# Four edits around the first stage and the routing of a decoder layer: identity transposes, a load in three parts, another issuer, another order of products

**Profile.** How to read it: one execution, slowest core, us unless ns; L and a number is a source line. 1 busy time by engine, 2 the same in 40 slices (tenths; PEclk the granted TensorE clock), 3 DMA queues, 4 the chain that set the end, 5 groups by cost and what they waited for, 6 DMA issues and landing times.

```text
span 606.8 us, 7103 instructions
## 1 busy us (share of the span) xinstructions
PE 578.4 (95%) x2410; PEld 239.6 (39%) x2410; DVE 144.5 (24%) x359; ACT 127.8 (21%) x333; POOL 91.9 (15%) x91
## 2 busy tenths in 40 slices
PE   7999999899999999899999998999999998888997
PEld 3454455733333333334343343333343433332445
DVE  1054863611211111111122110211111121111242
ACT  2029465412012020202021123012020202020031
POOL 2224321221011010101010110011010101000420
PEclk9999999989999999989999999999999999999999
DMA  8999967879999999979999999999999999999801
GB/s 346 302 241 371 419 238 300 312 279 422 420 418 422 421 422 419 423 302 424 421 421 420 419 422 420 416 420 421 419 423 419 422 421 421 419 422 421 339 17 52
DMA packets 37807, 225.68 MB, mean 372 GB/s; under 512 B 5673, under 2 KB 8305, under 8 KB 13212
## 3 DMA queue, kind: packets, MB, share of 16 engines
q1 hardware_dynamic: 32416, 218.90, 88.6%
q10 hardware_dynamic: 2812, 4.34, 2.4%
q0 software_dynamic: 2560, 2.19, 1.3%
HBM read 229.21 MB, written 2.19 MB: 381 GB/s over the span
## 4 chain that ended last, share of the span: by engine, by line
PE 72%; DMA 23%; DVE 2%; ACT 1%; issue 1%; POOL 1%; SPq 0%; DVEq 0%; POOLq 0%; ACTq 0%
PE bank L811 27%; PE bank L825 14%; DMA pg_space<-in_w_exp_down 9%; DMA ring<-in_w_exp_gate 8%; PE bank L845 7%; PE bank L558 6%; PE bank L918 5%; DMA ring<-in_w_exp_down 4%; PE bank L650 4%; PE bank L794 2%; PE bank L750 1%; PE bank L838 1%; PE bank L617 1%; DMA ring<-in_w_in 1%; PE bank L603 1%
## 5 line engine op out<-in xcount | busy, mean ns | idle before, releaser
L811 PE MATMUL bank<-ring,wo_space 128*64 128x512 f32 x640 | 147.4, 607 | 11.1 <-DMA ring<-in_w_exp_gate 7.7
L811 PEld LDWEIGHTS bank<-ring,wo_space 128*64 128x64 f32 x640 | 48.3, 140 | 105.9 <-issue 105.3
L1505 DVE TENSOR_TENSOR xs<-xs,bank 128x512 f32<-128x512 f32 x64 | 43.9, 688 | 141.8 <-PE bank L845 141.8
L845 PE MATMUL bank<-wo_space 128*128 128x512 f32 x128 | 67.2, 630 | 0.0
L495 POOL TENSOR_TENSOR wo_space<-zero 128x1024 f32<-128x1024 f32 x14 | 26.4, 1887 | 244.7 <-PE bank L794 244.7
L825 PE MATMUL bank<-pg_space,wo_space 128*64 128x512 f32 x256 | 57.1, 595 | 1.4 <-issue 0.8
L811 PE MATMUL bank<-wo_space 128*64 128x512 f32 x128 | 58.4, 599 | 0.0
L825 PE MATMUL bank<-ring,wo_space 128*64 128x512 f32 x256 | 56.9, 595 | 0.3 <-DMA ring<-in_w_exp_down 0.3
L558 PE MATMUL bank<-ring,xo_space 128*128 128x512 f32 x96 | 44.4, 614 | 0.4 <-DMA ring<-in_w_in 0.4
L1113 ACT ACTIVATE wo_space<-bank 128x512 f32<-128x512 f32 x16 | 9.6, 597 | 165.4 <-PE bank L811 165.4
L1115 ACT COPY wo_space<-bank 128x512 f32<-128x512 f32 x16 | 9.4, 587 | 146.7 <-PE bank L838 146.7
(11 more groups left out here) (202 smaller groups left out, 513.9 us busy)
## 6 DMA issues: line engine op xcount, KB each, us to landing
ring<-in_w_exp_gate SPq DMA_DIRECT2D x48, 1024.0 KB, 16.6
ring<-in_w_exp_up SPq DMA_DIRECT2D x32, 1024.0 KB, 18.4
ring<-in_w_exp_down SPq DMA_DIRECT2D x32, 1024.0 KB, 22.4
pg_space<-in_w_exp_down SPq DMA_DIRECT2D x32, 1024.0 KB, 26.5
spare<-in_w_exp_gate SPq DMA_DIRECT2D x8, 1024.0 KB, 21.6
qn_space<-in_w_exp_up SPq DMA_DIRECT2D x8, 1024.0 KB, 24.4
wo_space<-in_w_exp_up SPq DMA_DIRECT2D x8, 1024.0 KB, 20.4
wo_space<-in_w_exp_gate SPq DMA_DIRECT2D x8, 1024.0 KB, 19.9
```

The lines of the kernel that those rows point to most:

```text
L811: mm = pe.matmul(bank[e * SLOTS:(e + 1) * SLOTS, 2 + part, :], xTe[:, 4 * half + k, e * SLOTS:(e + 1) * SLOTS], w[e][:, k, :], start=(half ...
L845: pe.matmul(bank[:, 4 * j + n, :], swT[:, j * P:(j + 1) * P], y_sb[:, n * 512:(n + 1) * 512], start=True, stop=True).then_inc(mix_mm, 1)
L1505: V.tensor_tensor(xn, xn, bank[:, 4 * j + n, :], ALU.add).then_inc(mix_added, 1)
```

**Timings so far.**

| what | before |
|---|---|
| median of three runs | 608.7 us (606.95 to 608.87) |
| the profiled execution: its time, its span | 608.52 us, 606.8 us |
| TensorE busy | 578.4 us (95%) |
| chain that ended last, by engine | PE 72%, DMA 23% |
| DMA rate in the slices of 15.2 us from 0 to 137 us | 346 302 241 371 419 238 300 312 279 GB/s |
| DMA rate in the 28 slices from 137 to 561 us | 416 to 424 GB/s in 27 of them, 302 GB/s in the one from 258 us |
| DMA rate in the last three slices | 339 17 52 GB/s |

**Task.**

```python
def reference(x, p, ...):
    h = rms_norm(x, attn_norm[i])
    qa, ka, va, qb, kb, vb = jnp.split(h @ w_in[i], SPLITS, axis=-1)      # w_in: 1024 x 1536
    ...                                                                   # norms of q and k per head
    o_a = swa_attention(qa, ka, va, swa_sinks[i], swa_tbl)                # 8 heads, window 128
    o_b = moba_attention(qb, kb, vb, moba_tbl)                            # 8 heads, causal
    mix = jnp.concatenate([rms_norm(o_a, ...), rms_norm(o_b, ...)], axis=-1)
    x = x + mix @ w_out[i]                                                # w_out: 1024 x 1024
    hf = rms_norm(x, ffn_norm[i]).reshape(B * S, D)
    # top-1 of 4 groups, top-2 of its 8 experts; 32 experts of (1024 x 512, 1024 x 512, 512 x 1024)
    x = x + hier_moe(hf, ...)
    gate = jax.nn.sigmoid(rms_norm(x, ple_norm[i]) @ w_ple_gate[i])
    x = x + gate * rms_norm(p[i] @ w_ple_proj[i], ple_out_norm[i])
    return x
```

**Patch.** Ten transposes of the identity into an unused part of PSUM stand at the head of TensorE's program, and five more at each of two places in the routing. The first chunk of w_in is loaded as three DMAs of 512 columns with a semaphore each, and the first three products wait for one each. The two halves of w_out that ScalarE issued are issued by GpSimd. In the routing, both gathers of the second block come ahead of the row product, and the product of the counts moves behind it. GpSimd clears the second half of the slots when the row numbers have been taken, no longer when the gather is done.

```diff
@@ sync
-                sp.dma_start(w_in_sb[:, k, :], t["w_in"][0, k * P:(k + 1) * P, :]).then_inc(win_in[k], 16)
+                if k:
+                    sp.dma_start(w_in_sb[:, k, :], t["w_in"][0, k * P:(k + 1) * P, :]).then_inc(win_in[k], 16)
+                else:
+                    for n in range(NQKV):
+                        sp.dma_start(w_in_sb[:, 0, n * 512:(n + 1) * 512],
+                                     t["w_in"][0, 0:P, n * 512:(n + 1) * 512]).then_inc(first_win_in[n], 16)
@@ gpsimd
             small(table_rows, table[:, :, :], table_out)
+            pool.wait_ge(bias_in, 16)
+            for g in range(2):
+                small(*w_out_half(g, 1), wout_in[2 * g + 1])
...
-                pool.wait_ge(gather_mm, 2)
+                pool.wait_ge(row_ready, 1)
                 pool.memset(x_slots[:, 0:512], 0.0).then_inc(rows_clear, 1)
@@ tensor
-            pe.wait_ge(consts, 6)
-            pe.wait_ge(pool_chain, 3)
+            pe.wait_ge(pool_chain, 2)
+            for n in range(WARM):                          # WARM = 10
+                pe.transpose(bank[:, 0, (n % 4) * P:(n % 4 + 1) * P], ident[:, :], ident[:, :])
             pe.wait_ge(attn_in, 16)
...
                         pe.wait_ge(xt_ready, k // 4 + 1)
-                        pe.wait_ge(win_in[k], 16)
+                        if k:
+                            pe.wait_ge(win_in[k], 16)
                     for n in range(NQKV):
+                        if j == 0 and k == 0:
+                            pe.wait_ge(first_win_in[n], 16)
...
             qkv(0, range(1))
             x_transposes(1)
+            pe.wait_ge(consts, 6)
+            pe.wait_ge(pool_chain, 3)
...
             p_transposes()
+            keep_busy(5)                                   # five identity transposes into bank 2
             pe.wait_ge(member_ready, 2)
             pe.matmul(bank[:, 7, 0:E], before[:, :], member[:, 1, :], start=False, stop=True).then_inc(rank_mm, 1)
-            for j in range(NT):
-                mm = pe.matmul(bank[:, 4, 0:E], ones[:, :], member[:, j, :], start=(j == 0), stop=(j == NT - 1))
-            mm.then_inc(rank_mm, 1)
+            keep_busy(5)
             pe.wait_ge(sel_ready, 1)
             pe.wait_ge(h_ready, 4)
             gather_first(1, 0)
+            gather_first(1, 1)
             for j in range(NT):
                 mm = pe.matmul(bank[:, 3, 128:129], sel[:, j, 2:4, :].rearrange("p e s -> p (e s)"), token[:, j:j + 1],
                                start=(j == 0), stop=(j == NT - 1))
             mm.then_inc(row_mm, 1)
-            gather_first(1, 1)
+            for j in range(NT):
+                mm = pe.matmul(bank[:, 4, 0:E], ones[:, :], member[:, j, :], start=(j == 0), stop=(j == NT - 1))
+            mm.then_inc(rank_mm, 1)
@@ scalar
             actv.dma_start(bias, toeplitz).then_inc(bias_in, 16)
-            actv.wait_ge(bias_in, 16)
-            for g in range(2):
-                actv.dma_start(*w_out_half(g, 1)).then_inc(wout_in[2 * g + 1], 16)
```

More of the change, by code:

```diff
@@ L73, in build_program @@
     PLE_TURN = 4
+    WARM = 10
     BY_USE = range(RING)
@@ L200, in build_program @@
         win_in = [sem(f"win_in{k}") for k in range(KD)]
+        first_win_in = [sem(f"first_win_in{n}") for n in range(NQKV)]
         wout_in = [sem(f"wout_in{k}") for k in range(4)]
@@ L774, in _, with keep_busy @@
             p_transposes()
+            def keep_busy(n):
+                for at in range(n):
+                    pe.transpose(bank[:, 2, at % 4 * P:(at % 4 + 1) * P], ident[:, :], ident[:, :])
+            keep_busy(5)
             pe.wait_ge(member_ready, 2)
             pe.matmul(bank[:, 7, 0:E], before[:, :], member[:, 1, :], start=False, stop=True).then_inc(rank_mm, 1)
-            for j in range(NT):
-                mm = pe.matmul(bank[:, 4, 0:E], ones[:, :], member[:, j, :], start=(j == 0), stop=(j == NT - 1))
-            mm.then_inc(rank_mm, 1)
+            keep_busy(5)
             pe.wait_ge(sel_ready, 1)
```

**Outcome.** The edit hardly moved the run time (-0.37%).

The change took 605.96 us, the median of 15 runs (604.16 to 606.65). The kernel before, run beside it, took 607.78 us, also of 15 runs (605.98 to 608.9). The ratio is 0.9963 with a 95% interval of 0.9951 to 0.9975, so the kernel is faster by 0.25 to 0.49%. That is 1.8 us by the medians. The forecast was 604.7 us, a gain of 4.0 us. Run again beside two other kernels, the change took 605.14 us against 608.21 us, ratio 0.9952 (0.9929 to 0.9976).

The account below looks back on a forecast made before the run. TensorE's w_in products bound the first 40 us; from about 130 us the expert-weight stream, startable once TensorE has read the first slots. 608.7 - 1.6 (front) - 2.4 (routing) = 604.7 us, range 602.6 to 607.3.

Parts of the forecast that it names:

- 1.6 from the first stage: Front, products with w_in: TensorE made fast early, load in columns and w_out halves by GpSimd together gain 1.6 us.
- 2.4 from the routing: Routing, 118 to 126 us: of 3.4 us lost to the lowered clock, transposes in TensorE's waits return 2.4 us net.
- TensorE's arrival at the first expert slots sets the end: Expert weights, from about 130 us: the stream starts only when TensorE has read the first slots, so earlier arrival moves the end.
- the half clock in the routing can be held off: Routing, 118 to 126 us: ten transposes fit TensorE's waits; if they hold the clock, most of 3.4 us returns.
- the new order of products is nearly neutral: Routing, second block: the order only swaps the 0.65 us row product and the 1.92 us gather.
- The count product moved onto the path: Routing: the count product goes from a wait to the path and costs 0.3 us.
- ten identity transposes at the head make TensorE fast: Front: ten transposes while x is on its way speed the first six w_in instructions, 1.7 us at most.
- w_in did arrive fast enough: Front: w_in arrives faster than TensorE uses it, so the gain there passes on.
- the load in columns saves 0.1 to 0.3 us: Front: removes most of the 0.44 us wait for w_in, input transposes limit next; 0.1 to 0.3 us.
- w_out's halves could land late through GpSimd's queue: Front and attention: ScalarE waits to scale late halves, attention slips by more than the gain; 611 us, slower chance 0.06.
- GpSimd's issuing is needed to let a lead through: Front: GpSimd issuing w_out halves frees ScalarE when earlier products need it; earns nothing itself but lets the gain through.

**Why the prediction was right in direction and too large in size.**

The forecast was a gain of 4.0 us, 1.6 from the first stage and 2.4 from the routing. The medians showed 1.8 us over 15 runs each (605.96 against 607.78 us) and 3.1 us in a later set (605.14 against 608.21). The forecast time of 604.7 us came nearer than the forecast gain because it started from a median of three runs, 608.7 us, that lay 0.9 us above the same kernel's median of 15 runs.

The main cause of the measured gain is the clock in the routing. TensorE ran at 1.2 GHz there in many executions of the kernel before; transposes placed in its waits keep it at 2.4 GHz. These transposes alone, in the old order of products, took 606.24 against 608.21 us (ratio 0.9976, 0.9957 to 0.9995). The mean granted clock of a run was 0.991 or 0.992 in 31 of 56 runs of before, and in none of the 70 runs of the five kernels that had the transposes in the routing. All three profiled executions without these transposes show half clock there, and none of the six with them. By the means of the runs the routing's transposes alone gained 1.3 us and all edits of the routing 1.5 us, and the whole change 2.1 and 2.9 us in its two sets of runs. One result limits this: with the routing's transposes taken out of the changed kernel, the median of nine runs was 605.76 us, no slower than the change, though two of the nine took 608.89 and 609.37 us.

Of the rest about 1 us seems to come from the first stage (w_in's first chunk in columns, w_out's halves by GpSimd), by a way that stays open. Kernels with these edits and the routing's transposes lie 1.2 to 1.3 us in the mean below those with the routing's edits or transposes alone, and the head's transposes are not needed for it (605.38 us without them). In the profiled executions it is not visible at the first expert products, which start at 121.05 to 121.22 us with these edits (119.77 with the six plain matmuls) and at 120.77 and 121.32 us without. Part of it may be the second fall of the clock, near 256 us: among kernels with the routing's transposes, 11 of 46 runs with the edits of the first stage had a mean clock of 0.994, and 12 of 24 without.

Point by point:

- That TensorE's arrival at the first expert slots sets the end, since the weights stream without a pause from there: right. In the two profiled executions, before and after, the first request that reuses a ring buffer came 2.75 us earlier (124.83 against 127.58 us) and the last group of down products 2.25 us earlier (563.22 against 565.47 us). The stretch between adds a spread of its own, from the half clock near 256 us, which lasted 3.4 us in seven profiled executions and 6.8 us in two; the forecast didn't treat it.
- That the half clock in the routing can be held off and that its loss is on the path: right. 2.9 us came back between the start of the second block's gather and the end of the first pair's products in the profiled executions. The forecast counted 2.4 us, and this term was mis-sized: it was read from one trace, whose half clock lasted 6.8 us. The same routing stood at half clock for only some 3.4 us in another trace, and 25 of the 56 runs of before had a mean clock of 0.994 or more, which counts all slow stretches together. The runs at 0.991 or 0.992 had a median of 608.81 us and the others of 607.15. The edits of the routing alone were worth 1.8 us by the medians.
- That the new order of products is nearly neutral: right within what the runs can tell. With the new order and the transposes, the front as before, the kernel took 606.51 against 608.35 us, with the transposes alone 606.24 against 608.21 us, both 0.9976. Without the routing's transposes, but with the edits of the first stage, the new order took 605.76 us and the old one 607.24 us, a difference that 9 and 12 runs don't settle. The count product moved onto the path cost 0.47 us in the chain, where 0.3 was forecast. The order by itself did not keep the clock: with the routing's transposes taken out of the changed kernel the granted clock was 0.50 from 120 to 126 us in its profiled execution.
- That ten identity transposes at the head make TensorE fast for the first products with w_in, 1.6 us with the earlier load: this step failed. The six products took 4.75 us after the change and 4.31 before, TensorE became fast at about 10.3 us against 9.7 (in the eight profiled executions with or without these transposes the first products always took 4.3 to 4.9 us), and without the head transposes the kernel took 605.38 us against 605.14 with them. That the term exists was right: with six plain matmuls of the same identity in their place the six products took 2.84 us, and the lead of about 1.5 us was still there at the first expert products (119.77 against 121.22 us), so w_in did arrive fast enough. Its median, 605.02 us, isn't clear of the change's, so the 1.6 us are not shown in time.
- That the load in columns saves 0.1 to 0.3 us: the products did begin 0.27 us earlier (6.42 against 6.69 us), but at the slow clock, and the lead was gone by 18.9 us. The three edits of the first stage together, with the old routing, took 607.24 against 608.35 us, an interval of 0.9965 to 1.0002. How much is in that is open; the load in columns and the w_out halves were not timed apart from each other.
- That w_out's halves could land late through GpSimd's queue, which would have cost time: it did not happen. ScalarE scaled the first of them from 48.3 us on; before it was 48.2 us. That GpSimd's issuing is needed to let a lead through was not tested: the change had no lead, and the kernel with six matmuls, whose lead went through, had GpSimd issue them too.

The forecast thus read both slow stretches rightly as stretches at half clock. It took for granted that identity transposes on TensorE would end the first one, and it took one execution's loss in the second for that of the typical one.

The Trainium skill, page "TensorE: Matmul & The Clock Gate", section "What's actually happening", says that the gate grants either half or the full clock. The traces agree: the stretches inside a fall show 0.50 and the others 1.00. The same section of the Trainium skill says that one kernel shows different numbers of slow matmuls from run to run. The traces agree: the six first products took 4.75 us in one profiled execution of the change and 4.54 us in another. Later slow stretches differ too: over 56 runs of the kernel before the mean granted clock was between 0.991 and 1.0, and the time between 604.1 and 609.44 us. The section "Seeing it yourself" of that page of the Trainium skill warns against full trust in the recorded clock events. That holds here for the first 10 us, where the record reads 1.00 and the weight loads are 0.85 us apart instead of 0.43.

**What to carry to other kernels.**

Before pricing a stretch at half clock, look at the mean granted clock of many runs: one trace shows one draw, and the gain to expect is the average loss (here 1.3 us), not the loss in the trace (2.9 us). Then look through the whole trace for other slow stretches, since the mean clock adds them up. Idle slots ahead of a dense stage can be filled with dummy transposes to hold the clock, where TensorE would wait for another engine anyway. To raise the clock at the start, try plain matmuls (seen to work in one trace here) and check the spacing of the next products; how long the dummy work may take is set by when the first data lands.

**What the runs showed of the hardware that was not expected.**

- Identity transposes and plain matmuls of the same matrix did not act alike on a slow TensorE, as far as one profiled execution of the latter shows. Ten transposes (2.39 us) followed by the eight of x (1.97 us) left it slow until about 10.3 us; twelve instructions of plain matmuls (2.93 us) had it fast by 6.85 us, the first product's start. In the routing, where TensorE was fast already, transposes were enough to keep it so.
- The fast state was lost although TensorE was hardly idle: from 114 to 118 us in the kernel before it was busy 3.06 of 4.00 us, largely with narrow or short products, and the clock fell at about 119 us.
- A wait of 3.8 us for weights was followed by half clock in all nine profiled executions, for 3.4 us in seven and 6.8 us in two. Sixteen products took 5.35 us (half clock for 3.4 us) and 6.55 us (6.8 us) instead of 3.65. This stretch is untouched by the change and is what a next step could take up.
- The bias table landed later: the SP queue, which waits for it, issued its next load at 31.16 us after the change and at 30.06 before. In the profiled executions with the edits of the first stage this lies between 30.20 and 31.37 us, in those without between 29.96 and 30.23. GpSimd issues the w_out halves only after that landing, so they are not the reason; the split of the first load may be, which was not tested alone. TensorE was still at its products with w_in then, and nothing waited for the table.
